# Modulation columns at the end of a panel, two accumulators in place of four, and a one-row matmul

## The chip, the core and the metric

The kernel runs on one core of one Trainium2 chip. It is a hand-scheduled program for that core's engines: TensorE (PE), VectorE (DVE), ScalarE (ACT), GpSimd (POOL) and SyncE (SP), which issues the transfers. The metric is the device time of one execution in microseconds; the median over several executions is compared. The time before is 4087.64 us, the median of 3 runs.

## The reference, cut to what matters

Two transformer blocks run one after the other on 256 tokens of width 1024. The first has two layers; each begins with a modulation of its input by a vector c:

```
c_act = silu(c)
for l in range(2):
    mod = c_act @ ada_w[l] + ada_b[l]                 # 1024 -> 6144
    sh1, sc1, gt1, sh2, sc2, gt2 = split(mod, 6)
    h = rms_norm(x, norm_mix[l]) * (1 + sc1) + sh1
    x = x + gt1 * hybrid_mixer(h, w_in[l], ...)       # begins with h @ w_in[l], 7696 columns
    h = rms_norm(x, norm_ffn[l]) * (1 + sc2) + sh2
    x = x + gt2 * (swiglu(h) if l == 0 else moe_swiglu(h))
```

The second block is another mixer (state space, dilated attention, attention to a memory), and then PEER: each token scores 128 x 128 experts by the sum of two scores, takes the best 16 for each of 8 heads, and mixes rows of two tables of 16384 rows with gate times gelu:

```
i1, i2, gate = top 16 of pairs of keys                # per token and head
out = sum over (i1, i2) of gate * gelu(h . down[i1, i2]) * up[i1, i2]
```

The kernel builds the gates as a dense grid: for each token, a 128 x 128 matrix that is the sum over 128 choices of onehot(i1) * gate times onehot(i2).

## The kernel before

Everything is a sequence of stages. In a stage each engine has its own list of instructions in a fixed order, and the lists meet only through semaphores: `wait_ge` stops an engine until a count is reached, and all that stands behind it on that engine waits too.

`project` (stage "projections0" and "projections1" for the two layers) multiplies h by w_in. The weight comes in 15 panels of 512 columns (2 MB each). SP loads panel i into a ring of R = 3 slots; ACT rounds it into `high` (two buffers, two halves of a panel each, line 387); DVE makes the rest, `low`, as ring minus high, in place in the ring (line 429, two halves). PE then does 96 matmuls of 256 columns for a panel (line 374): four column blocks j, eight row blocks c, and three products each. Within j = 0, PE waits before c = 0 for the first half of `low`, and before c = 4 for the second. ACT may overwrite a `high` buffer once PE has finished the panel two before, so ACT and DVE prepare panel i + 1 while PE works on panel i. ACT copies each finished panel out of PSUM (line 421). Panels 0 to 5 also get a convolution on DVE and ACT, up to DVE's step 7.

`ModulationSums` runs beside it and works out the part of `mod` that is not yet needed: 8 jobs, each a 1024 x 512 piece of ada_w, for each layer. A job is 4 units; a unit is one transfer of 512 KB into one of four buffers (`branch_out`) and two operations on DVE, each of which adds 128 rows times c_act into an accumulator of 128 x 512 (line 605 for the first of a job, line 608 for the other seven). When the 8 operations of job n are done, `column(n)` on PE sums the accumulator over its 128 partitions: 4 matmuls with one moving column, written as 8 passes (line 628). The list `steps` says how many units DVE does in its step i, after it has made `low` of panel i:

```
steps = [3, 2, 0, 0, 0, 0, 0, 0, 4, 4, 4, 4, 4, 4, 3]
def loads(s):   for u in units of step s: SP waits made >= 2*(u-4)+2; loads unit u
def chunk(n,c): if c == 0 and n >= n_acc: dve.wait_ge(turned, n - n_acc + 1)
def units(s):   for u in units of step s: DVE waits for unit u; chunk(u // 4, 2*(u % 4) + e), e = 0, 1
def columns(s): for n in range(upto[s] // 4, upto[s + 1] // 4): column(n)   # upto: running sum of steps
def column(n):  pe.wait_ge(made, 8*n + 8); 4 matmuls; the last one raises `turned`
```

`n_acc` is the number of accumulators. So unit 8 (the first of job 2) is the last of step 8, unit 12 (job 3) the last of step 9, and so on to unit 28 (job 7), the last of step 13. PE calls `columns(i - 1)` in panel i: column 0 falls in panel 2, column 1 in panel 9, column 2 in panel 10, up to column 6 in panel 14; column 7 comes behind panel 14. SP's list alternates: the ring load of panel i + 3 (which waits until panel i is done), then `loads(i + 2)`.

`peer_scores` splits h into high and low and recasts three tables (identity, ones, iota) to the matmul's type on DVE (line 2683). `peer_grid` goes over 64 groups of four tokens. For each, PE writes iota minus i2 into PSUM with two matmuls of 512 columns (lines 2894 and 2895; the second one adds iota / 128 over 128 rows of ones), ACT squares it (2860) and turns it into the one-hot `second` (2868), DVE makes `first`, onehot(i1) times gate, with four operations (2878), PE multiplies first by second (four matmuls, 8 passes, line 2907), and DVE multiplies the result into the grid of gelus (2886). DVE may be two groups ahead in `first`, PE three in the distances.

Of the kernel before, what the change touches and what calls it, by code (L numbers as in the profile page):

```python
# [19 lines left out]
ALU = mybir.AluOpType  # L20
# [3 lines left out]
P = 128  # L24
# [289 lines left out]
def project(k, name, src, norm, parts, h, dest, ahead=R, conv=None, extra=None):  # L314
# [6 lines left out]
    with ExitStack() as ctx:  # L321
# [7 lines left out]
        with k.stage(name) as st:  # L329
# [29 lines left out]
            @block.tensor  # L359
            def _(pe):  # L360
                nm.sums(pe)
                for i, (g, blk) in enumerate(panels):
                    if i >= R:
                        pe.wait_ge(copied, i - R + 1)
                    hi = high[:, i % H].rearrange("p (c n) -> p c n", c=KC)
                    lo = k.low[:, g % R].rearrange("p (c n) -> p c n", c=KC)
                    for j in range(4):
                        for c in range(KC):
                            if i == 0 and j == 0:
                                pe.wait_ge(nm.split, c + 1)  # L370
                            if j == 0 and c % 4 == 0:
                                pe.wait_ge(low_made, 2 * i + c // 4 + 1)
                            for n, (w, x) in enumerate(((hi, nm.high), (hi, nm.low), (lo, nm.high))):
                                mm = pe.matmul(half(k.ps, 4 * (g % R) + j), w[:, c, j * P:(j + 1) * P], x[:, c],  # L374
                                               start=(c == 0 and n == 0), stop=(c == KC - 1 and n == 2))
                        if extra is not None and j == 0:
                            extra.columns(pe, i - 1)
                    mm.then_inc(k.used, 1)
                if extra is not None:
                    extra.columns(pe, n_all - 1)  # L380

# [75 lines left out]
def row_bc(ap, n):  # L457

    return ap.unsqueeze(1).to_broadcast([ap.shape[0], n, ap.shape[1]])
# [2110 lines left out]
PEER_RAW, PEER_HIGH, QUAD = 6, 3, 4  # L2570
# [65 lines left out]
def peer_scores(k, m):  # L2636

    H = PH
    qt, kn, kt, sc = m.qt, m.kn, m.kt, m.sc
    with k.stage("peer_scores") as st:  # L2640
        block = st.block
        in_keys, turned, moved, scored, scores_out, h_made, h_split = st.signals(7)

        @block.gpsimd
        def _(pool):
            st.clear_last(pool)

        @block.sync
        def _(sp):
            sp.dma_start(kn[:], k.a["peer_sub_keys_2"][0].rearrange("h c k d -> k (h c) d")).then_inc(in_keys, 16)  # L2650
            for n in range(PEER_RAW):
                m.load(sp, n)

        def four(b):
            return k.ps[:, b:b + 4, :].rearrange("p b (e t) -> p (b e) t", e=4)

        @block.tensor
        def _(pe):
            pe.wait_ge(in_keys, 16)
            for n in range(2 * H):  # L2660
                mm = pe.transpose(four(0)[:, n], kn[:, n], k.ident)
            mm.then_inc(turned, 1)
            pe.wait_ge(moved, 1)
            for i in range(TT):
                for n in range(2 * H):
                    mm = pe.matmul(four(4 * (1 - i))[:, n], qt[:, n, i * P:(i + 1) * P], kt[:, n], start=True, stop=True)
                mm.then_inc(scored, 1)

        @block.scalar
        def _(act):  # L2670
            act.activation(m.h_high[:], k.h, ACT.Copy).then_inc(h_made, 1)
            act.wait_ge(turned, 1)
            act.activation(kt[:], four(0), ACT.Copy).then_inc(moved, 1)
            for i in range(TT):
                act.wait_ge(scored, i + 1)
                act.activation(sc[:, i], four(4 * (1 - i)), ACT.Copy).then_inc(scores_out, 1)

        @block.vector
        def _(dve):
            dve.wait_ge(h_made, 1)  # L2680
            dve.tensor_tensor(m.h_low[:], k.h, m.h_high[:].bitcast(F32), ALU.subtract).then_inc(h_split, 1)
            for dst, src, scale in ((m.ident, k.ident, 1.0), (m.ones, k.ones, 1.0), (m.iota, k.iota, 1.0 / P)):
                dve.tensor_scalar(dst[:], src, scale, None, ALU.mult).then_inc(h_split, 1)


def peer_values(k, m):
# [153 lines left out]
def peer_grid(k, m):  # L2840
# [5 lines left out]
    with k.stage("peer_grid") as st:  # L2846
# [41 lines left out]
        @block.tensor  # L2888
        def _(pe):
            def distance(n):  # L2890
                if n >= 4:
                    pe.wait_ge(squared, n - 3)
                out = k.ps[:, 4 + n % 4, :]
                pe.matmul(out, m.ident[:], col_bc(m.i2_minus[:, n * QUAD:(n + 1) * QUAD], NK), start=True, stop=False)
                pe.matmul(out, m.ones[:], row_bc(m.iota[:], QUAD), start=False, stop=True).then_inc(apart, 1)
            distance(0)
            distance(1)
            distance(2)
            for n in range(N):
                if n + 3 < N:  # L2900
                    distance(n + 3)
                pe.wait_ge(made_first, QUAD * n + QUAD)
                pe.wait_ge(made_second, n + 1)
                if n >= 4:
                    pe.wait_ge(weighed, n - 3)
                for q in range(QUAD):
                    mm = pe.matmul(k.ps[:, n % 4, q * NK:(q + 1) * NK], m.first[:, n % 4, q], m.second[:, n % 4, q], start=True, stop=True)
                mm.then_inc(multiplied, 1)
# [164 lines left out]
def program(nc, a, out):  # L3073
    with ExitStack() as ctx:
# [3 lines left out]
        for l in range(L):  # L3078
            with ExitStack() as lc:
                if l == 0:  # L3080
                    first_modulation(k)
                k.o = k.sb(f"branch_out{l}", [P, 16, T], ctx=lc)[:]
                k.proj = k.sb(f"projected{l}", [P, NBLK1, T], ctx=lc)[:]
                with ExitStack() as pc:
                    extra = ModulationSums(k, k.sb(f"modulation_sums{l}", [P, 4, 512], ctx=pc),
                                           k.o.rearrange("p (u e) t -> p u (e t)", u=4).rearrange("p u (e n) -> p u e n", e=2),
                                           [(l, j) for j in range(FIRST_JOBS, 12)], [3, 2, 0, 0, 0, 0, 0, 0, 4, 4, 4, 4, 4, 4, 3])
                    project(k, f"projections{l}", k.xT, (k.mod[:, l, 8:16], k.mod[:, l, 0:8]), [(f"in_a{l}", 8, 0), (f"in_b{l}", 7, 32)],
                            k.h, k.proj, conv=(0, 6, f"conv{l}", None), extra=extra)
                delta_rule(k, l)  # L3090
                stick_breaking(k, l)
                s = k.start
                branches(k, f"branches{l}", [([(s[f"up_dn{l}"], None), (s[f"up_dn{l}"] + 1, None)], 0),
                                             ([(s[f"up_sb{l}"], 4)], 8)], (GD0, GS0), s[f"out{l}"], k.mod[:, l, 16:24],
                         0)
# [69 lines left out]
```

## Time and profile before

| | us |
|---|---|
| median of 3 runs | 4087.64 |
| lowest, highest | 4078.25, 4089.33 |
| the profiled execution, its own time | 4078.25 |
| its span in the profile | 4076.3 |
| PE busy with matmuls | 3675.6 (90% of the span) |
| DVE busy | 2452.4 (60%) |
| ACT busy | 1851.7 (45%) |
| mean granted clock of TensorE | 0.918 |
| a ring load of 2 MB of w_in, issue to landing, median of 48 | 8.6 |

The span is the time from the first to the last instruction of the profiled execution; 1.95 us of its own time lie around it. Busy time is a sum over stages with different limits. Overlapping passes of PE are counted once. A line of a timeline gives the start, the duration, the engine, the source line, the operation, what it writes and reads, its shape and the count; in square brackets stands how long the engine sat idle before it, and what released it.

### The profile page before, as it was taken

How to read it: one execution, taken by the hardware profiler on the slowest of the kernel's cores; microseconds unless marked ns; L12 is line 12 of the kernel's file. 1: busy time of each engine (PE TensorE's matmuls, PEld its weight loads, DVE VectorE, ACT ScalarE, POOL GpSimd, SP SyncE). 2: the span in 40 equal slices, each digit the busy share in tenths (PEclk: the TensorE clock that was granted, in tenths of full speed). 3: DMA queues.
4: the chain of work that ended last, by engine and by line, in shares of the span. 5: the costliest groups of instructions: out<-in, count | busy, mean ns of one | idle time of the engine just before them, and what ended most of it. 6: DMA issues, size and time to landing. Idle time of an engine off the chain costs nothing. (4 is left out here: it accounts for less than half of the span.)

```text
span 4076.3 us, 54661 instructions
## 1 busy us (share of the span) xinstructions
PE 3675.6 (90%) x21553; PEld 3184.2 (78%) x21553; DVE 2452.4 (60%) x3041; ACT 1851.7 (45%) x1978; POOL 53.4 (1%) x27
## 2 busy tenths in 40 slices
PE   5988789989887789999999996898578899999999
PEld 4978569989785657778777776797357899987887
DVE  5847225558462358888888873353423488676665
ACT  3522513445215056667677662353231344464554
POOL 0000000000000000000000000000000000000000
PEclk7988789989797799999999998898679899999999
DMA  6740036548300259999999982253003355512554
GB/s 223 260 158 6 1 115 223 200 171 281 111 1 21 83 191 361 362 363 366 361 361 362 361 308 93 104 186 114 6 5 130 119 181 181 181 62 93 193 193 160
DMA packets 296869, 739.06 MB, mean 181 GB/s; under 512 B 17449, under 2 KB 17904, under 8 KB 291312
## 3 DMA queue, kind: packets, MB, share of 16 engines
q1 hardware_dynamic: 296688, 736.60, 51.2%
q8 instruction: 119, 1.95, 0.2%
q14 instruction: 62, 0.51, 0.0%
HBM read 735.50 MB, written 1.05 MB: 181 GB/s over the span
## 5 line engine op out<-in xcount | busy, mean ns | idle before, releaser
L1877 DVE TENSOR_TENSOR weight_ring_low<-weight_ring,weights_high 128x2048 fp32r<-128x2048 f32 x336 | 773.3, 2343 | 149.3 <-ACT weights_high L1823 149.3
L1823 ACT ACTIVATE weights_high<-weight_ring 128x2048 fp32r<-128x2048 f32 x336 | 618.3, 1908 | 7.1 <-DMA weight_ring<-in_moe_w 7.1
L374 PE MATMUL psum_all<-h_high_projections,high_projections 128*128 128x256 f32 x1536 | 438.3, 285 | 25.5 <-DVE h_low_projections L309 25.4
L374 PE MATMUL psum_all<-h_low_projections,high_projections 128*128 128x256 f32 x1536 | 434.0, 283 | 0.0
L374 PE MATMUL psum_all<-h_high_projections,weight_ring_low 128*128 128x256 f32 x1536 | 433.6, 282 | 0.0
L1765 PE MATMUL psum_all<-weights_high,expert_in_turn_high 128*128 128x512 f32 x896 | 359.8, 402 | 17.7 <-DVE weight_ring_low L1877 11.6
L1765 PE MATMUL psum_all<-weights_high,expert_in_turn_low 128*128 128x512 f32 x896 | 356.7, 398 | 0.0
L1765 PE MATMUL psum_all<-weight_ring_low,expert_in_turn_high 128*128 128x512 f32 x896 | 352.1, 393 | 0.0
L374 PEld LDWEIGHTS psum_all<-h_high_projections,high_projections 128*128 128x128 f32 x1536 | 292.1, 190 | 30.1 <-DVE h_low_projections L309 30.0
L2714 PE MATMUL psum_all<-peer_h_high,expert_rows_high 128*128 128x256 f32 x1024 | 291.1, 284 | 5.0 <-DVE expert_rows_low L2762 5.0
L374 PEld LDWEIGHTS psum_all<-h_low_projections,high_projections 128*128 128x128 f32 x1536 | 293.7, 191 | 0.0
L374 PEld LDWEIGHTS psum_all<-h_high_projections,weight_ring_low 128*128 128x128 f32 x1536 | 293.3, 191 | 0.0
L2714 PE MATMUL psum_all<-peer_h_low,expert_rows_high 128*128 128x256 f32 x1024 | 290.7, 284 | 0.0
L2714 PE MATMUL psum_all<-peer_h_high,expert_rows_low 128*128 128x256 f32 x1024 | 290.7, 284 | 0.0
L429 DVE TENSOR_TENSOR weight_ring_low<-weight_ring,high_projections 128x2048 fp32r<-128x2048 f32 x96 | 215.8, 2287 | 122.8 <-ACT high_projections L387 122.8
L2736 ACT ACTIVATE expert_rows_high<-expert_rows 128x1024 fp32r<-128x1024 f32 x128 | 135.3, 1058 | 193.0 <-PE psum_all L2714 190.9
L1765 PEld LDWEIGHTS psum_all<-weights_high,expert_in_turn_high 128*128 128x128 f32 x896 | 168.8, 188 | 61.7 <-issue 20.7
L2762 DVE TENSOR_TENSOR expert_rows_low<-expert_rows,expert_rows_high 128x1024 fp32r<-128x1024 f32 x128 | 156.6, 1225 | 98.6 <-ACT expert_rows_high L2736 96.7
L2714 PEld LDWEIGHTS psum_all<-peer_h_high,expert_rows_high 128*128 128x128 f32 x1024 | 197.6, 193 | 5.4 <-DVE expert_rows_low L2762 5.4
L1765 PEld LDWEIGHTS psum_all<-weight_ring_low,expert_in_turn_high 128*128 128x128 f32 x896 | 168.8, 188 | 40.3
L2714 PEld LDWEIGHTS psum_all<-peer_h_low,expert_rows_high 128*128 128x128 f32 x1024 | 197.6, 193 | 0.0
L2714 PEld LDWEIGHTS psum_all<-peer_h_high,expert_rows_low 128*128 128x128 f32 x1024 | 197.5, 193 | 0.0
(572 smaller groups left out, 7633.2 us busy)
## 6 DMA issues: line engine op xcount, KB each, us to landing
weight_ring<-in_moe_w SPq DMA_DIRECT2D x336, 1024.0 KB, 5.1
weight_ring<-in_w_in SPq DMA_DIRECT2D x48, 2048.0 KB, 8.6
expert_rows<-in_peer_down SPq DMA_DIRECT2D x128, 512.0 KB, 3.3
expert_rows<-in_peer_up SPq DMA_DIRECT2D x128, 512.0 KB, 3.3
weight_ring<-in_ffn_halves SPq DMA_DIRECT2D x42, 1024.0 KB, 6.1
branch_out<-in_ada_w SPq DMA_DIRECT2D x64, 512.0 KB, 9.8
weight_ring<-in_w_out SPq DMA_DIRECT2D x6, 2048.0 KB, 7.8
weight_ring<-in_ada_w SPq DMA_DIRECT2D x4, 2048.0 KB, 11.6
```

Source lines behind the costliest of these rows:

```text
L374: mm = pe.matmul(half(k.ps, 4 * (g % R) + j), w[:, c, j * P:(j + 1) * P], x[:, c], start=(c == 0 and n == 0), stop=(c == KC - 1 and n == 2))
L429: dve.tensor_tensor(k.low[:, g % R, part], k.ring[:, g % R, part], high[:, i % H, part].bitcast(F32), ALU.subtract).then_inc(low_made, 1)
L1765: mm = pe.matmul(k.ps[:, q, :], x[:, c], w[:, c], start=(c == 0 and n == 0), stop=(c == KC - 1 and n == 2))
L1823: act.activation(high[:, q, h * HALF:(h + 1) * HALF], k.ring[:, q, h * HALF:(h + 1) * HALF], ACT.Copy).then_inc(high_made[q], 1)
L1877: dve.tensor_tensor(k.low[:, q, part], k.ring[:, q, part], high[:, q, part].bitcast(F32), ALU.subtract).then_inc(low_made[q], 1)
L2714: mm = pe.matmul(half(k.ps, 2 * (s % 3)), w, x[:, c], start=(c == 0 and q == 0), stop=(c == KC - 1 and q == 2))
L2736: act.activation(m.high[:, n % PEER_HIGH], m.raw[:, n % PEER_RAW], ACT.Copy).then_inc(high_made, 1)
L2762: dve.tensor_tensor(m.low[:, n % PEER_RAW], m.raw[:, n % PEER_RAW], m.high[:, n % PEER_HIGH].bitcast(F32), ALU.subtract).then_inc(low_made, 1)
```

## The change

Four edits. (1) In `project`, `extra.columns(pe, i - 1)` moves from behind block j = 0 of panel i to behind its last block, after the matmul that raises `used`. (2) The stage's accumulators go from 4 to 2, so `n_acc` is 2. (3) The recast of the three tables is a copy instead of a multiplication, and iota is no longer divided by 128. (4) In `peer_grid`, the second matmul of a distance contracts over one row of ones and of iota instead of over 128.

```
@@ project @@
                             for n, (w, x) in enumerate(((hi, nm.high), (hi, nm.low), (lo, nm.high))):
                                 mm = pe.matmul(half(k.ps, 4 * (g % R) + j), w[:, c, j * P:(j + 1) * P], x[:, c],
                                                start=(c == 0 and n == 0), stop=(c == KC - 1 and n == 2))
-                        if extra is not None and j == 0:
-                            extra.columns(pe, i - 1)
                     mm.then_inc(k.used, 1)
+                    if extra is not None:
+                        extra.columns(pe, i - 1)
                 if extra is not None:
                     extra.columns(pe, n_all - 1)
@@ peer_scores @@
-            for dst, src, scale in ((m.ident, k.ident, 1.0), (m.ones, k.ones, 1.0), (m.iota, k.iota, 1.0 / P)):
-                dve.tensor_scalar(dst[:], src, scale, None, ALU.mult).then_inc(h_split, 1)
+            for dst, src in ((m.ident, k.ident), (m.ones, k.ones), (m.iota, k.iota)):
+                dve.tensor_copy(dst[:], src).then_inc(h_split, 1)
@@ peer_grid, distance @@
-                pe.matmul(out, m.ones[:], row_bc(m.iota[:], QUAD), start=False, stop=True).then_inc(apart, 1)
+                pe.matmul(out, m.ones[0:1], row_bc(m.iota[0:1], QUAD), start=False, stop=True).then_inc(apart, 1)
@@ program @@
-                    extra = ModulationSums(k, k.sb(f"modulation_sums{l}", [P, 4, 512], ctx=pc),
+                    extra = ModulationSums(k, k.sb(f"modulation_sums{l}", [P, 2, 512], ctx=pc),
```

## Rows read from the trace of the kernel before

**Rows 1.** The page's head: the span and the number of instructions.

```profile
span 4076.3 us, 54661 instructions
```

**Rows 2.** Busy time by stretch: second half of the projections, layer 0, layer 1.

```profile
core 0: us, PE busy (x) PEld busy (x) DVE busy (x) ACT busy (x) POOL busy (x), PEclk, DMA share, GB/s
176.90:250.10 73.20, 73.20 (x627) 73.20 (x626) 53.80 (x55) 24.19 (x16) 0.00 (x0) 1.00 0.90 318
977.20:1050.40 73.20, 73.20 (x627) 73.20 (x625) 54.11 (x56) 24.17 (x17) 0.00 (x0) 1.00 0.90 317
```

**Rows 3.** Timeline of DVE while PE works on panels 8 and 9, layer 0.

```profile
175.84 4.82 DVE L608 SCALAR_TENSOR_TENSOR modulation_sums<-branch_out,c_act,modulation_sums 128x512 f32<-128x512 f32 x6 [1.31 <-DMA branch_out<-in_ada_w]
180.58 0.48 DVE L605 TENSOR_SCALAR modulation_sums<-branch_out,c_act 128x512 f32<-128x512 f32 x1
181.10 0.75 DVE L608 SCALAR_TENSOR_TENSOR modulation_sums<-branch_out,c_act,modulation_sums 128x512 f32<-128x512 f32 x1
181.77 4.49 DVE L429 TENSOR_TENSOR weight_ring_low<-weight_ring,high_projections 128x2048 fp32r<-128x2048 f32 x2
```

**Rows 4.** Timeline of ACT: panels copied out as they end, layer 0.

```profile
165.62 1.03 ACT L421 ACTIVATE projected<-psum_all 128x1024 f32<-128x1024 f32 x1 [5.44 <-PE psum_all L374]
...
176.93 1.03 ACT L421 ACTIVATE projected<-psum_all 128x1024 f32<-128x1024 f32 x1 [6.67 <-PE psum_all L374]
...
189.13 1.03 ACT L421 ACTIVATE projected<-psum_all 128x1024 f32<-128x1024 f32 x1 [7.57 <-PE psum_all L374]
```

**Rows 5.** Timeline of PE around column 1 and the start of panel 10.

```profile
179.56 0.95 PE L628 MATMUL psum_all<-tables,modulation_sums 128*128 128x1 f32 x8
...
188.81 0.28 PE L374 MATMUL psum_all<-h_high_projections,weight_ring_low 128*128 128x256 f32 x1
188.93 0.28 PE L374 MATMUL psum_all<-h_high_projections,high_projections 128*128 128x256 f32 x1
```

**Rows 6.** Timeline of all engines at the end of that stage.

```profile
249.94 0.94 PE L628 MATMUL psum_all<-tables,modulation_sums 128*128 128x1 f32 x8
...
250.93 0.64 DVE L637 TENSOR_TENSOR mod<-psum_all,param_cols 128x4 f32<-128x4 f32 x8 [9.95 <-PE psum_all L628]
```

**Rows 7.** DVE's halves of a panel, by source line.

```profile
L429 DVE TENSOR_TENSOR weight_ring_low<-weight_ring,high_projections x96: 2279/2285/2294, 60.1 to 2789.7; 128x2048 fp32r<-128x2048 f32 x96
```

**Rows 8.** Timeline of PE: three restarts after a hole, elsewhere in the kernel.

```profile
72.42 0.58 PE L374 MATMUL psum_all<-h_high_projections,high_projections 128*128 128x256 f32 x1 [2.18 <-DVE h_low_projections L309]
...
78.67 0.28 PE L374 MATMUL psum_all<-h_high_projections,high_projections 128*128 128x256 f32 x1
...
833.26 0.58 PE L1558 MATMUL psum_all<-ffn_hidden_high,ffn_high 128*128 128x256 f32 x1 [3.42 <-DVE weight_ring_low L1609]
...
833.85 0.41 PE L1558 MATMUL psum_all<-ffn_hidden_high,weight_ring_low 128*128 128x256 f32 x1
834.06 0.41 PE L1558 MATMUL psum_all<-ffn_hidden_high,ffn_high 128*128 128x256 f32 x1
...
1377.63 2.64 PE L709 MATMUL psum_all<-sq_norm_ffn,tables 128*128 128x256 f32 x11 [3.34 <-ACT sq_norm_ffn L701]
```

**Rows 9.** Busy time by stretch, after two of those restarts.

```profile
833.00:837.00 4.00, 3.74 (x20) 3.74 (x21) 0.66 (x2) 1.91 (x1) 0.00 (x0) 0.58 0.23 98
...
1377.60:1382.00 4.40, 3.72 (x16) 2.96 (x16) 0.42 (x1) 2.97 (x5) 0.00 (x0) 1.00 0.02 4
```

**Rows 10.** Busy time of a stretch of peer_grid, columns as in rows 2.

```profile
3604.00:3640.00 36.00, 35.73 (x231) 27.50 (x229) 36.00 (x112) 25.67 (x46) 0.00 (x0) 1.00 0.00 1
```

**Rows 11.** peer_grid between 3610 and 3690 us, by line and form.

```profile
L2907 PEld LDWEIGHTS psum_all<-peer_second,peer_first 128*128 128x128 f32 x395 | 47.8, 191 | 21.2 <-DVE peer_first L2878 21.2
...
L2895 PE MATMUL psum_all<-peer_iota,peer_ones 128*128 128x512 f32 x49 | 19.3, 395 | 0.0
```

**Rows 12.** Timeline: the recast in peer_scores, and one-row matmuls in peer_mix.

```profile
3201.47 0.22 DVE L2683 TENSOR_SCALAR peer_iota<-tables 128x128 fp32r<-128x128 f32 x1
...
3704.70 7.19 PE L2941 MATMUL psum_all<-tables,zero_row 1*128 1x512 f32 x8 [3.31 <-POOL zero_row L2926]
```


## The prediction

> **What bounds the kernel now.** I read the page first: a span of 4076.3 us [rows 1], of which PE is busy 90% (the table). That names an engine, not a place, so I took the stretches that the four edits touch, one by one. A row of such a stretch gives for each engine the busy time and the number of instructions, then TensorE's granted clock (1.00 is 2.4 GHz, 0.50 is 1.2 GHz) and the DMA share. From panel 8 to the end of the projections PE is busy 73.20 of 73.20 us at clock 1.00, in layer 0 and in layer 1 alike [rows 2]: this stretch is PE's, to the last tenth. DVE is busy 54 of the 73 us there. That looks like plenty of room, but a share does not say when DVE works. So the third view is DVE's timeline [rows 3], the fourth the ends of panels as ACT sees them [rows 4], the fifth PE around a column [rows 5]. A panel without a column takes 176.93 - 165.62 = 11.31 us, one with a column 189.13 - 176.93 = 12.20 us [rows 4], so a column costs PE 0.89 us. peer_grid is the other way round: DVE is busy 36.00 of 36.00 us [rows 10].
>
> **Edits 1 and 2 together: where the accumulator is asked for, and where it comes free.** With two accumulators the first operation of job n waits until column n - 2 is done. Only steps 8 to 13 matter, since job 1 has a free one. Job 2 (step 8) asks for column 0, which PE did in panel 2: no wait. Job 3 is unit 12, the last unit of DVE's step 9, and asks for column 1. DVE is at that unit at 180.58 us (line 605, the row that opens a job) [rows 3]. Edit 1 puts column 1 behind panel 9, and panel 9 ends at 188.93, where panel 10 starts now [rows 5]. So DVE waits 8.4 us there, where it has four accumulators and no wait today. What is queued behind it on DVE is `low` of panel 10, now made from 181.77 [rows 3], and PE waits for that. The same holds for job 4 (step 10, column 2, panel 11 late), job 5 (step 11, panel 12), job 6 (step 12, panel 13) and job 7 (step 13, panel 14): five stalls in a layer, ten in all. It locks itself in: each panel ends later, and so does the column that DVE waits for.
>
> One stall, step by step. Panel 9 has the same work, 96 matmuls and a column, so it still ends at 188.93. The column now stands last and starts 0.89 earlier, at 188.04; its block lasts 0.95 us [rows 5], so it is done at 188.98. DVE follows a column by 0.05 us (the column at 249.94 lasts 0.94, DVE starts at 250.93) [rows 6]: 189.03. The two operations of unit 12 take 181.77 - 180.58 = 1.19 us [rows 3]: 190.22. The first half of `low` takes 2.28 us [rows 7]: 192.50, and I give PE the same 0.05 to follow: 192.55 instead of 188.93, a hole of 3.62 us. Then 12 matmuls at 0.118 us each (11.31 / 96) bring PE to 193.97. The second half is ready at 190.22 + 4.49 [rows 3] + 0.05 = 194.76: a second hole of 0.79. Together 4.41 us for each stall, and the period of a panel goes from 12.20 to 16.61 us. 10 x 4.41 = **44.1 us**.
>
> Nothing covers it: PE has no idle time in these stretches. Behind DVE's wait nothing else falls late. Units 13 to 15 follow `low` of panel 10 (4.8 us for three units, as the six operations at 175.84 [rows 3]) and are done near 199.5, before the next column at 205.6 (188.98 + 16.61). SP waits for unit 12 before it loads unit 16, and behind that stands the ring load of panel 12. It goes out at 190.2 and lands some 10 us later (8.6 is the median, in the table), while ACT wants it only when panel 10 ends, near 205. ACT's rounding needs only `used`, which is raised ahead of the column. Columns moved: 16, at 0.89 before and after, nothing gained or lost. Column 7 and the end of the stage stay as they are relative to each other [rows 6].
>
> **What the clock adds to a stall.** A hole of this kind can cost clock as well. After the hole of 3.42 us before 833.26, in the same kind of stream, matmuls follow at 0.21 us [rows 8], and the granted clock is 0.58 over four microseconds [rows 9], so about 3.4 us of them at 1.2 GHz. After the hole of 3.34 us before 1377.63 [rows 8] the clock stayed at 1.00 [rows 9]. The low matmuls after 72.42 lasted until 78.67, 6.3 us [rows 8]. At low clock the 12 matmuls ahead of the second half take 2.55 us where 2.21 are free, so 0.3 is lost, and half of every further microsecond at low clock. That gives nothing if the clock holds, 0.7 with 3.4 us low, and 2.2 with 6.3 us low (3.7 more at 44%, since 0.12 takes the place of 0.21). I take 0.5, between the two restarts with the nearest holes, and with it the slower first matmul after a hole. 10 x 0.5 = **5 us**, with ends of 0 and 22. The Trainium skill, "TensorE: Matmul & The Clock Gate", section "HAM oscillation", holds that a wait between bursts of matmuls that comes back each round makes every burst start at half clock. By it all ten stalls would pay 0.7 or more, 51 us or more with the holes; the two restarts in the trace go one for it and one against.
>
> **Edit 4, one row in place of 128.** The matmul at line 2895 takes 395 ns and streams the same 512 columns. In peer_grid PE waits for DVE: 21.2 us in 80 us are idle before `first` is ready [rows 11], with DVE busy without a break [rows 10]. A cheaper matmul gives nothing; even if it cost nothing, DVE sets the pace. A dearer one has 21.2 / 49 groups = 0.43 us of room for each. The nearest one-row rows are 8 passes in 7.19 us, 0.90 each, at clock 0.50 and in another mode [rows 12]. I take 0, since that row is far off in clock; the upper end is (0.90 - 0.24 - 0.43) x 64 = 15 us, with 0.24 as an estimate of what the matmul holds PE for today: twice the 0.12 us at which matmuls of 256 columns follow each other [rows 5]. The Trainium skill, same page, section "Why this matters for your kernels", says that a matmul over 32 rows takes as long as one over 128; by it, too, the term is 0, and no run here shows one row at 2.4 GHz yet.
>
> **Edit 3.** Three operations of 0.22 us [rows 12] become copies. No instruction is recorded as waiting for line 2683. Bounds: 0, or at most 0.66 us gained; I take 0.
>
> **Sum.** 44.1 + 5 + 0 + 0 = 49 us. Against the profiled execution, 4078.25 us (1.95 around its span), that is 4127. This execution is the fastest of three and 9.4 below the median, so against the median of 4087.64 it is **4137 us**.
>
> **The rivals.**
> *A. Each restart is cold for as long as the longest seen.* 4.4 + 2.2 for each stall, 66 us: 4154. For it: 72.42 to 78.67 [rows 8], and by the page's rule above every burst starts cold. Against: that restart came out of a stretch that was low already.
> *B. The one-row matmul slows peer_grid.* 15 us on top of 49: 4152. For it: [rows 12]. Against: the same 512 columns, and 0.43 us of room.
> *C. No wait arises.* If a column came before DVE asks again, all edits are free: 4087.6. Against: 180.58 in [rows 3] and 188.93 in [rows 5]. It decides if DVE reaches the job's first operation 8.4 us later than it does.
> *D. Faster.* If DVE, not PE, set the pace of these panels, PE would idle at every boundary, and a column there would be free, where inside block j = 0 it costs 0.89. 16 x 0.89 = 14 us gained: 4073. The point is again a DVE later by 8.4 us or more. Against: PE busy 73.20 of 73.20 [rows 2].
>
> **How the numbers follow.** The stall as worked out 0.81, A 0.09, B 0.04, C 0.04, D 0.02. A measurement tells this kernel from no change at about 0.3%, 12 us. The stalls, A and B are slower: 0.94; C is the same, 0.04; D faster, 0.02. The range: at the low end the holes alone on the profiled execution, 4078.25 + 44 = 4122, less a little for a stall that is partly covered: 4119. At the high end A on the median, 4154, and a little for the highest of the runs: 4157. Both ends lie on one side, so this is also the likeliest case's own range.
>
> **What the changed kernel's profile would show.** PE waits before line 374 for `low` (line 429) of panels 10 to 14 in both layers, 10 times about 3.6 us and 10 times about 0.8. DVE waits at line 605 for PE's column, five times a layer, 8.4 us the first time and about 6 later (205.6 less 199.5). Panel ends are 16.6 us apart from panel 10 on, 12.20 before. In peer_grid DVE stays busy without a break and the stage keeps its length. The prediction is wrong if DVE does not wait at line 605, if PE has other cover in that stretch, or if peer_grid gets longer.

## The result and the profile after

The changed kernel takes 4224.70 us, the median of 4 runs (4219.86 to 4232.13), where the kernel before takes 4084.41 (4 runs, 4078.25 to 4089.33): 1.0346 times as long, with an interval of 1.0323 to 1.0369. That is 140 us more, where 49 us were forecast with a range that ended at 4157. All five executions lie above 4219. The profiled execution took 4238.30 us, with a span of 4236.4 and a mean granted clock of 0.896 (0.918 before).

**The projections.** The stalls stand where they were forecast. These are the waits of layer 0 in that stretch (total, times, longest); layer 1 has 38.0 and 18.7 us, again five times each:

```profile
DVE modulation_sums L605 <- PE psum_all L628: 37.7, 5, 8.4
...
PE psum_all L374 <- DVE weight_ring_low L429: 18.7, 5, 3.7
```

DVE's timeline, which answers to [rows 3]: unit 12, now after a wait of 8.44 us, and behind it the two halves of `low`.

```profile
188.58 0.49 DVE L605 TENSOR_SCALAR modulation_sums<-branch_out,c_act 128x512 f32<-128x512 f32 x1 [8.44 <-PE psum_all L628]
189.10 0.75 DVE L608 SCALAR_TENSOR_TENSOR modulation_sums<-branch_out,c_act,modulation_sums 128x512 f32<-128x512 f32 x1
189.77 4.49 DVE L429 TENSOR_TENSOR weight_ring_low<-weight_ring,high_projections 128x2048 fp32r<-128x2048 f32 x2
```

PE's timeline, which answers to [rows 5]: column 1, the hole, and the first matmuls of panel 10 at low clock (0.21 us apart) until 197.4, where they follow at 0.12 again:

```profile
187.53 0.95 PE L628 MATMUL psum_all<-tables,modulation_sums 128*128 128x1 f32 x8
192.21 0.55 PE L374 MATMUL psum_all<-h_high_projections,high_projections 128*128 128x256 f32 x1 [3.73 <-DVE weight_ring_low L429]
192.55 0.42 PE L374 MATMUL psum_all<-h_low_projections,high_projections 128*128 128x256 f32 x1
...
197.25 0.35 PE L374 MATMUL psum_all<-h_high_projections,weight_ring_low 128*128 128x256 f32 x1
197.44 0.28 PE L374 MATMUL psum_all<-h_high_projections,high_projections 128*128 128x256 f32 x1
```

ACT's copies of finished panels, which answer to [rows 4]. From panel 9 to the last one, 277.36 - 187.72 = 89.64 us, where five panels with a column took 5 x 12.20 = 61.0 before. So five stalls cost 28.6 us, and 28.2 in layer 1. The panels end 17.4 to 18.7 us apart; 16.6 was forecast.

```profile
187.72 1.02 ACT L421 ACTIVATE projected<-psum_all 128x1024 f32<-128x1024 f32 x1 [6.67 <-PE psum_all L374]
...
206.12 1.02 ACT L421 ACTIVATE projected<-psum_all 128x1024 f32<-128x1024 f32 x1 [13.78 <-PE psum_all L374]
...
277.36 1.02 ACT L421 ACTIVATE projected<-psum_all 128x1024 f32<-128x1024 f32 x1 [17.72 <-PE psum_all L374]
```

Busy time by stretch, columns as in [rows 2]. The first two rows begin at the first and the last restart of layer 0 and answer to [rows 9], the others are peer_grid and answer to [rows 10]:

```profile
192.20:196.50 4.30, 4.29 (x20) 4.30 (x21) 4.16 (x4) 0.14 (x1) 0.00 (x0) 0.50 1.03 384
...
263.10:269.00 5.90, 5.90 (x28) 5.90 (x28) 5.62 (x6) 0.00 (x0) 0.00 (x0) 0.50 0.44 163
3661.50:3665.30 3.80, 3.00 (x9) 1.34 (x8) 2.95 (x12) 2.18 (x5) 0.00 (x0) 1.00 0.41 141
3665.30:3700.00 34.70, 34.70 (x112) 25.07 (x111) 17.80 (x52) 13.07 (x24) 0.00 (x0) 0.50 0.00 1
3700.00:3860.00 160.00, 160.00 (x514) 116.65 (x515) 87.71 (x256) 56.23 (x101) 0.00 (x0) 0.50 0.00 1
```

Over the first 3.5 to 5.9 us after each of the ten restarts the granted clock is 0.50 to 0.59, so each stall is a hole and a slow stretch. In eight of them matmuls are 0.21 us apart from the start; after 210.60 and 1019.56 they first follow at 0.12, and the clock falls half a microsecond in. The pace of 0.12 is back 2.9 to 5.9 us after the restart.

**peer_grid.** From its first matmul to the first of line 2941 it takes 202.4 us, 107.3 before (3597.4 to 3704.7). [rows 10] had DVE busy without a break and the clock at 1.00; now the clock is 0.50 in the two stretches from 3665.30 to 3860, 194.7 us, and PE is busy for all of them. The timeline shows a group at either clock. A matmul's own duration overlaps the next, so read the distances between starts:

```profile
3662.34 0.46 PE L2894 MATMUL psum_all<-peer_second_list,peer_ident 128*128 128x512 f32 x1 [0.80 <-PEq L231]
...
3662.73 0.18 PEld L2895 LDWEIGHTS psum_all<-peer_iota,peer_ones 1*128 1x128 f32 x1 [0.23 <-issue]
3662.73 0.50 PE L2895 MATMUL psum_all<-peer_iota,peer_ones 1*128 1x512 f32 x1
...
3667.65 0.77 PE L2894 MATMUL psum_all<-peer_second_list,peer_ident 128*128 128x512 f32 x1
...
3668.35 0.28 PEld L2895 LDWEIGHTS psum_all<-peer_iota,peer_ones 1*128 1x128 f32 x1 [0.44 <-issue]
3668.35 0.79 PE L2895 MATMUL psum_all<-peer_iota,peer_ones 1*128 1x512 f32 x1
...
3669.07 2.08 PE L2907 MATMUL psum_all<-peer_second,peer_first 128*128 128x128 f32 x8
...
3670.80 0.77 PE L2894 MATMUL psum_all<-peer_second_list,peer_ident 128*128 128x512 f32 x1
```

A group takes 3670.80 - 3667.65 = 3.15 us, where it took 1.62 before. Now DVE waits for PE in 63 of the 64 groups, and the one-row weight load has idle time of its own before it ("issue": nothing that the profile shows held it):

```profile
DVE pair_grid L2886 <- PE psum_all L2907: 89.8, 63, 2.5
PEld psum_all L2895 <- issue: 27.2, 64, 0.4
```

The sum on the profiled executions: 28.6 + 28.2 in the projections, 95.1 in peer_grid, 151.9 together of 4238.3 - 4078.3 = 160. The other 8 lie in stages that no edit touches. The largest piece is between 2492.6 and 3201.2 us of before, which now takes 725.0 us in place of 708.6, at a mean granted clock of 0.81 in place of 0.84; other stages give some of that back.

### The profile page after: what moved, and what is told of

Read it like the earlier page. It is cut to its first block and busy times, and to the rows that moved or that the text cites. A ratio compares the mean times of both kernels' runs of the same rounds, so it can differ in the third digit from the quotient of the medians.

```text
span 4236.4 us, 54665 instructions
## 1 busy us (share of the span) xinstructions
PE 3801.3 (90%) x21553; PEld 3272.0 (77%) x21553; DVE 2458.3 (58%) x3041; ACT 1851.6 (44%) x1978; POOL 53.4 (1%) x27
## 5 line engine op out<-in xcount | busy, mean ns | idle before, releaser
L374 PE MATMUL psum_all<-h_high_projections,high_projections 128*128 128x256 f32 x1536 | 448.9, 292 | 62.9 <-DVE weight_ring_low L429 37.3
L374 PE MATMUL psum_all<-h_low_projections,high_projections 128*128 128x256 f32 x1536 | 444.3, 289 | 0.0
L374 PEld LDWEIGHTS psum_all<-h_high_projections,high_projections 128*128 128x128 f32 x1536 | 301.2, 196 | 68.0 <-issue 37.9
L374 PEld LDWEIGHTS psum_all<-h_high_projections,weight_ring_low 128*128 128x128 f32 x1536 | 304.5, 198 | 0.0
L374 PEld LDWEIGHTS psum_all<-h_low_projections,high_projections 128*128 128x128 f32 x1536 | 302.4, 197 | 0.0
L421 ACT ACTIVATE projected<-psum_all 128x1024 f32<-128x1024 f32 x48 | 49.3, 1026 | 350.0 <-PE psum_all L374 350.0
```

Source lines behind the costliest of these rows:

```text
L421: act.activation(dest[:, blk:blk + 4], out, ACT.Copy).then_inc(copied, 1)
```

## The experiments

Each ratio is against the kernel before, from runs on the same chip; the stage is peer_grid, from its first matmul to the first of line 2941, in the profiled execution.

| kernel | median us | ratio (interval) | stage us | its clock |
|---|---|---|---|---|
| before | 4079.6 to 4084.4 | 1 | 107.3 | 1.00 |
| after | 4224.70 | 1.0346 (1.0323 to 1.0369) | 202.4 | 0.50 after 3 us |
| edits 1, 2 | 4137.51 | 1.0147 (1.0129 to 1.0166) | 107.3 | 1.00 |
| edit 1 | 4081.59 | 1.0002 (0.9987 to 1.0018) | 107.3 | 1.00 |
| edit 2 | 4084.07 | 1.0005 (0.9990 to 1.0019) | 107.3 | 1.00 |
| edit 1, 3 accumulators | 4081.12 | 0.9995 (0.9983 to 1.0006) | 107.2 | 1.00 |
| one row | 4178.00 | 1.0244 (1.0224 to 1.0264) | 200.6 | 0.50 after 4 us |
| 32 rows | 4175.83 | 1.0243 (1.0211 to 1.0274) | 200.6 | 0.50 after 4 us |
| 64 rows | 4094.09 | 1.0033 (1.0014 to 1.0051) | 122.4 | 0.50 for 17 us |
| one row in groups 32 to 63 | 4084.33 | 1.0005 (0.9989 to 1.0022) | 108.8 | 1.00 |
| one row in groups 0 to 7 | 4090.46 | 1.0013 (0.9996 to 1.0031) | 116.1 | 0.50 for 17 us |
| one row in groups 3 to 63 | 4095.17 | 1.0026 (1.0013 to 1.0039) | 113.7 | 1.00 |
| one row, first matmul three times | 4112.59 | 1.0070 (1.0044 to 1.0096) | 142.7 | 1.00 |
| 128 rows, first matmul three times | 4089.66 | 1.0017 (1.0006 to 1.0028) | 117.7 | 1.00 |
| 128 rows, 127 of them zeros | 4079.16 | 0.9991 (0.9976 to 1.0005) | 107.3 | 1.00 |
| 128 rows in line 2941 | 4073.74 | 0.9973 (0.9962 to 0.9985) | 107.3 | 1.00 |

**Edits 1 and 2 alone**

```
-                        if extra is not None and j == 0:
-                            extra.columns(pe, i - 1)
                     mm.then_inc(k.used, 1)
+                    if extra is not None:
+                        extra.columns(pe, i - 1)
...
-    extra = ModulationSums(k, k.sb(f"modulation_sums{l}", [P, 4, 512], ctx=pc),
+    extra = ModulationSums(k, k.sb(f"modulation_sums{l}", [P, 2, 512], ctx=pc),
```

> Edits 1 and 2 alone (columns behind the panel, two accumulators), peer_grid as before. Theory S (the stalls cost what the trace of the changed kernel shows, 28.5 us in layer 0 and 28.2 in layer 1): 50 to 57 us slower than before, and peer_grid takes 104 us with clock 1.00. Rival R (the two halves of the change act on each other, for instance the stalls move something that lets the clock fall in peer_grid): 100 us or more slower, with peer_grid low.

Measured: 57.7 us between the medians. The two stretches of projections and one of peer_grid:

```profile
188.10:276.00 87.90, 69.23 (x507) 69.04 (x507) 50.33 (x50) 18.76 (x13) 0.00 (x0) 0.86 0.61 216
1014.00:1104.00 90.00, 71.34 (x528) 71.15 (x528) 50.32 (x50) 19.77 (x14) 0.00 (x0) 0.87 0.61 212
3641.00:3743.00 102.00, 99.31 (x632) 75.61 (x631) 101.54 (x315) 70.34 (x128) 0.00 (x0) 1.00 0.01 4
```

PE is busy 69 of 88 us, where it had no idle time in [rows 2]; peer_grid is as before. From panel end to panel end the two layers are 28.6 and 28.2 us longer than before, 56.8 together, so the projections account for the 58 us. (The profiled execution was the fastest of the five, 17 us under their median; executions of the kernel before alone range from 4073.34 to 4096.44.)

**Edit 4 alone**

```
-  ... (m.iota, k.iota, 1.0 / P)
+  ... (m.iota, k.iota, 1.0 / 1)
-  pe.matmul(out, m.ones[:], row_bc(m.iota[:], QUAD), start=False, stop=True).then_inc(apart, 1)
+  pe.matmul(out, m.ones[0:1], row_bc(m.iota[0:1], QUAD), start=False, stop=True).then_inc(apart, 1)
```

> Edit 4 alone (one row in place of 128 in the second matmul of a distance, iota not divided). Theory G (the one-row matmul alone does it): peer_grid takes 200 us at clock 0.50, 90 to 96 us slower than before. Rival R (it needs the other edits): within 10 us of before.

Measured: 98 us between the medians, and the whole of it in one stage:

```profile
3597.80:3601.50 3.70, 3.66 (x11) 1.80 (x12) 3.17 (x12) 2.50 (x5) 0.00 (x0) 1.00 0.47 144
3601.50:3790.00 188.50, 188.50 (x601) 135.96 (x599) 102.30 (x298) 67.08 (x121) 0.00 (x0) 0.50 0.00 1
```

58 and 98 make 156; the two together measure 140. The intervals in microseconds (53 to 68, 91 to 108, and 132 to 151 for both) leave room for the 16 between. In the profiled executions the pieces add up: 56.8 for edits 1 and 2, 93.3 in peer_grid for edit 4, and 56.8 and 95.1 in the kernel with all edits. So no sign of an interaction is left.

**Edit 1 alone, edit 2 alone, and three accumulators.** The moved column with 4 accumulators; the column in its old place with 2; the moved column with 3.

> Edit 1 alone (columns behind the panel, four accumulators). The theory of the prediction: DVE never asks for an accumulator in vain, no idle time of PE in the projections, within 3 us of before. Rival (a column between two panels is dear in itself, since the next panel's first weights can't be loaded behind it): up to 14 columns times some tenths of a microsecond, 5 to 10 us slower.

> Edit 2 alone (two accumulators, columns still behind the first block of a panel). DVE asks for the accumulator of job 3 at 180.58 us and column 1 ends at 180.51, so the wait is near zero in the first round. Theory S: DVE waits at most about 1 us in each of ten steps, PE has 4 us of room for `low`, so within 3 us of before. Rival (any wait for an accumulator locks itself in): 10 us or more slower.

> Edit 1 with three accumulators instead of two, peer_grid as before. Theory S: job n then waits for column n - 3, which ended a panel earlier, so DVE never waits and the time is that of before within 3 us. Rival (what costs is one accumulator fewer than the panel's rhythm needs, at any number under four): a part of the 56 us remains, 10 us or more slower.

None of the three can be told from no change. With edit 1 alone PE has no idle time at all in layer 0:

```profile
176.90:250.10 73.20, 73.20 (x627) 73.20 (x626) 54.02 (x55) 24.88 (x17) 0.00 (x0) 1.00 0.90 319
```

With edit 2 alone DVE does wait for the column, in layer 0 for 2.6 us in three waits (2.2 in three in layer 1), and none reaches PE:

```profile
DVE modulation_sums L605 <- PE psum_all L628: 2.6, 3, 1.2
```

With three accumulators that wait is gone and PE is busy 73.20 of 73.20. So the stall needs both edits: the column a panel late, and a ring too short to bridge it.

**One row late, one row early.** Only the groups named use one row; they take its weights from a second table of ones. In the other groups the ones are divided by 128 instead of iota, which gives the same sum.

```
+ rows = slice(0, 1) if n >= 32 else slice(0, P)      # late;  early: n < 8
+ pe.matmul(out, (m.one_row if n >= 32 else m.ones)[rows], row_bc(m.iota[rows], QUAD), start=False, stop=True)
```

> One row only in groups 32 to 63 of peer_grid, 128 rows in groups 0 to 31 (ones divided by 128 there instead of iota). Theory S (the clock falls only because the stage begins with distances alone, and one-row groups keep it low but don't bring it down): the second half stays at clock 1.00 and about 1.65 us a group, within 6 us of before. Theory F (one-row groups bring it down wherever they begin): the second half takes 3.15 us a group as in the changed kernel, 32 x (3.15 - 1.62) = 49 us slower.

> One row only in groups 0 to 7 of peer_grid, 128 rows from group 8 on. Theory T (the clock comes back as soon as 128-row groups run): 8 x 1.5 = 12 us and up to 7 us for the return, 12 to 20 us slower. Rival L (once low, also groups of 128 rows stay low): a group at 1.2 GHz takes at least 2 x 0.43 + 8 x 0.21 = 2.5 us, so 55 to 65 us slower.

Neither median can be told from before, so both readings rest on the profiled executions. Late, 32 one-row groups cost 1.5 us in the stage, and the clock never falls. A one-row group at 2.4 GHz:

```profile
3690.01 0.46 PE L2894 MATMUL psum_all<-peer_second_list,peer_ident 128*128 128x512 f32 x1
...
3690.40 0.18 PEld L2896 LDWEIGHTS psum_all<-peer_iota,peer_one_row 1*128 1x128 f32 x1 [0.23 <-issue]
3690.40 0.50 PE L2896 MATMUL psum_all<-peer_iota,peer_one_row 1*128 1x512 f32 x1
3690.82 0.97 PEld L2908 LDWEIGHTS psum_all<-peer_second,peer_first 128*128 128x128 f32 x8 [0.24 <-issue]
3690.82 1.16 PE L2908 MATMUL psum_all<-peer_second,peer_first 128*128 128x128 f32 x8
...
3691.74 0.46 PE L2894 MATMUL psum_all<-peer_second_list,peer_ident 128*128 128x512 f32 x1
```

It takes 3691.74 - 3690.01 = 1.73 us instead of 1.62. The one-row load and the 128-row load behind it both start only when the matmul ahead is issued (0.23 and 0.24 idle), so PE needs 0.39 + 0.42 us for the pair where it needed 0.30 + 0.23 (before, between the starts at 3600.76, 3601.06 and 3601.29, where PE waits for nothing), and 0.92 us for the product where it needed 0.81 (3601.29 to 3602.10). That is 0.39 more on 1.34. Before, PE took 1.62 because it waited for DVE, so 0.28 was free and 0.11 comes through. (Over 31 groups that makes 3.4 us; the stage then ends 8.25 us after its last distance begins, in place of 10.05.) Early, the same instructions bring the clock down 3.1 us into the stage:

```profile
3609.50:3612.60 3.10, 3.06 (x8) 1.44 (x8) 3.05 (x12) 1.89 (x4) 0.00 (x0) 1.00 0.45 172
3612.60:3623.00 10.40, 10.40 (x33) 7.41 (x34) 5.14 (x16) 4.51 (x9) 0.00 (x0) 0.50 0.01 2
...
3629.70:3722.00 92.30, 90.15 (x576) 68.93 (x576) 91.91 (x282) 61.90 (x111) 0.00 (x0) 1.00 0.00 1
```

It is back 17.1 us later, 2.4 us after the first distance with 128 rows. The stage is 8.8 us longer, less than the 12 to 20 expected, since the next groups catch up at 1.34 us each. The same one-row code thus has two paces: 1.73 us at high clock and 3.15 at low. What decides is whether the clock falls at the stage's beginning, where the first four distances follow each other with no product between.

**Fewer rows by halves: 32 and 64**

```
-  m.ones[:],    row_bc(m.iota[:], QUAD)
+  m.ones[0:32], row_bc(m.iota[0:32], QUAD)      # and 0:64; iota / 32 and / 64
```

> 32 rows in place of 128 (iota / 32). Theory of few rows: the clock falls as with one row, 80 to 95 us slower. Rival (only a single row does it): the clock holds, within 6 us of before.

> 64 rows in place of 128 (iota / 64). Theory W (a weight load over fewer than 128 rows is not taken ahead of the matmul before it, and that thins the beginning of the stage enough for the clock to fall): as with 32 rows, 85 to 95 us slower, the hole of 0.44 us ahead of each such load. Rival P (what counts is how many rows work): 64 rows keep the clock, and what is left is the load's 0.1 us a group, 5 to 10 us slower.

32 rows are one row over again:

```profile
3597.50:3788.00 190.50, 190.50 (x608) 137.96 (x608) 103.07 (x301) 68.38 (x123) 0.00 (x0) 0.50 0.00 1
```

64 rows lose the clock at the same place, but in the profiled execution it comes back by itself after 17.0 us and stays. The stage is 15.1 us longer, between the 5 to 10 and the 85 to 95 of the two expectations:

```profile
3604.90:3621.90 17.00, 17.00 (x54) 12.19 (x55) 8.69 (x26) 6.86 (x14) 0.00 (x0) 0.50 0.01 1
3621.90:3721.00 99.10, 99.07 (x581) 72.81 (x580) 97.33 (x283) 62.45 (x113) 0.00 (x0) 1.00 0.00 1
```

All three have the load that isn't taken ahead (0.23 us idle at 2.4 GHz, 0.44 at 1.2), and 64 rows go at 1.73 us a group too. So that exposed load alone does not explain the 93 us; what differs between 32 and 64 rows is only whether the clock comes back.

**Is it the clock? The first matmul of each distance issued three times, with one row and with 128.** This adds 128 matmuls of 512 columns whose result is overwritten.

```
+ for _ in range(2):
+     pe.matmul(out, m.ident[:], col_bc(m.i2_minus[:, n * QUAD:(n + 1) * QUAD], NK), start=True, stop=True)
  pe.matmul(out, m.ident[:], col_bc(m.i2_minus[:, n * QUAD:(n + 1) * QUAD], NK), start=True, stop=False)
```

> Edit 4 alone, and each distance's first matmul (128 rows, 512 columns) issued three times instead of once: the same result with 128 more matmuls on PE. Theory C (the loss of the changed kernel is the clock's): the clock stays at 1.00, a group takes about 1.34 + 0.3 + 2 x 0.22 = 2.1 us, peer_grid 135 us: 30 us slower than before, but 60 us faster than with edit 4 alone, with more work. Rival N (the one-row matmul is slow by itself and the clock follows): 3.15 + 2 x 0.43 = 4.0 us a group, 150 us slower than before.

> The kernel before with each distance's first matmul issued three times, 128 rows everywhere: the counterpart of e10. Theory C: PE becomes the bound at 1.34 + 0.44 = 1.78 us a group in place of 1.62, 10 us slower than before; e10's 33 us are these 10 and 0.3 to 0.36 us a group for a weight load that is not taken ahead. Rival: as slow as e10, so that the row count costs nothing at 2.4 GHz.

With one row and 128 matmuls more, the kernel is 65 us faster than with one row alone (4112.59 against 4178.00), at clock 1.00 throughout:

```profile
3605.00:3740.00 135.00, 134.73 (x754) 97.81 (x753) 106.01 (x308) 68.97 (x124) 0.00 (x0) 1.00 0.00 1
```

A group takes 2.17 us. With 128 rows the extra matmuls cost 10.4 us in the stage, 1.78 a group. PE sets the pace in both, so their difference is the whole price of one row at 2.4 GHz: 25.0 us, 0.39 a group. With edit 4 alone 0.28 us of it would be hidden behind DVE and some 7 us in all be left; the rest of its 93 us is clock and not work.

**One row in all but the first three groups**

> One row in groups 3 to 63, 128 rows only in the three distances with which peer_grid begins (61 of 64 matmuls changed). Theory S (the clock falls only because of the stage's beginning, three distances in a row with half of their matmuls of one row; once the products run beside them one-row groups keep it): clock 1.00, 1.65 us a group, within 6 us of before. Rival F (in e8 the high clock was only inherited for half a stage): it falls within the stage and stays down, 60 to 94 us slower.

The edit is that of the late kernel with `n >= 3`. 61 of the 64 matmuls have one row, and the clock holds:

```profile
3595.00:3702.00 107.00, 106.98 (x629) 78.64 (x627) 105.69 (x308) 68.52 (x124) 0.00 (x0) 1.00 0.00 1
```

The stage is 6.4 us longer than before and 87 us shorter than with the same matmul in all 64. Three matmuls at its head make the difference. The median is 11 us above before (5 to 16), a little more than the 6 expected.

**128 rows of which 127 are zeros**

```
- (m.ones, k.ones, 1.0),                                (m.iota, k.iota, 1.0 / P)
+ (m.ones, k.ident[:, 0:1].to_broadcast([P, P]), 1.0),  (m.iota, k.iota, 1.0)
```

> The second matmul of a distance over 128 rows as before, but in its weights only row 0 holds ones and 127 rows hold zeros (iota not divided): the same arithmetic as one row, the same instruction as 128. Theory I (the instruction's row count does it): within 3 us of before, clock 1.00, 1.62 us a group. Rival Z (rows of zeros count as rows that do nothing): the clock falls, 90 us slower.

The same sum as with one row, in the old instruction: nothing can be told from before, and the clock is 1.00. It is the rows that the instruction names that count, and not whether its weights there are zeros.

**The same thing the other way round: 128 rows in line 2941.** peer_mix opens and closes its sums with one-row matmuls in a mode of two passes. Here they become 128-row matmuls in one pass, of zeros with ones.

```
- pe.matmul(k.ps[:, 4 + b, :], zrow[:], k.ones[0:1, 0:1].to_broadcast([1, 512]), start=first, ...)
+ pe.matmul(k.ps[:, 4 + b, :], m.zero[:], m.ones[:, 0:1].to_broadcast([P, 512]), start=first, ...)
```

> A version that should beat both: the kernel before, and the one-row matmuls that open and close the accumulation in peer_mix (line 2941, 16 passes, 7.2 us at the start and 4.8 at the end) as matmuls over 128 rows in the type that takes one pass. Theory: 8 passes of 0.43 us at 1.2 GHz or 0.22 at 2.4 in their place, 5.4 us less at the start and up to 3.9 at the end, 7 to 9 us faster, 0.2%. Rival (the start of the stage waits for DVE's first rows anyway, and the clock at the end gives nothing back): within 3 us.

It is 11 us faster than before (6 to 16), more than the 7 to 9 expected, and beats both kernels. The opening answers to [rows 12]: 3717.22 - 3710.38 = 6.84 us to the first matmul of line 2964, where it took 3717.98 - 3704.70 = 13.28. The closing takes 1.03 us instead of 4.81.

```profile
3710.38 2.08 PE L2941 MATMUL psum_all<-peer_ones,peer_zero 128*128 128x512 f32 x4 [3.31 <-POOL zero_row L2926]
...
3717.22 0.70 PE L2964 MATMUL psum_all<-expert_rows_high,peer_coef_high 128*128 128x512 f32 x2
```

```profile
4065.49 1.03 PE L2941 MATMUL psum_all<-peer_ones,peer_zero 128*128 128x512 f32 x4
```

Half the passes and all rows change together here, so how much is due to the rows is not separated.

## Why the prediction was wrong

**What bounds the kernel, and the place of the stalls: right.** The first wait at line 605 was forecast as 8.4 us and is 8.44 in layer 0 and 8.41 in layer 1, and it comes five times in each. The later ones are longer than "about 6" (6.92 to 8.33), since the panels' period was longer. Two slips do no harm: the stretch of [rows 2] begins at the end of panel 8 and holds panels 9 to 14, and 14 columns move, not 16, since column 7 of each layer stays.

**One stall, step by step: right in the first hole, wrong in what follows.** I had panel 10 start 3.62 us late; PE's idle time there is 3.73. The second hole of 0.79 does not occur, because PE is slow enough by then to arrive late.

**What the clock adds: mis-sized.** I took 0.5 us for each stall, between a restart that stayed high and one that fell. All ten fell. The ten stalls cost 56.8 us, of which the first holes are 37.4; the remaining 19.4 stand against 7.9 + 5 = 12.9 in my sum. (My upper end was also added up wrong: 0.3 and 44% of 3.7 make 1.9 us a stall, not 2.2.) After the first hole, 24 matmuls took 197.44 - 192.21 = 5.23 us instead of 2.83. The rule that I cited, the Trainium skill, "TensorE: Matmul & The Clock Gate", section "HAM oscillation", has every burst start cold after such a recurring wait. The trace agrees in eight of ten restarts; in the other two the clock falls half a microsecond in. Rival A had this mechanism and 66 us as its price, and the truth lies between. Even so the two edits' kernel, at 58 us, stands within my range. This error alone would not have broken the prediction.

**Edit 4: this step failed.** I wrote that a dearer matmul has 0.43 us of room in each group, took 0 for the term, and gave 15 us as its upper end. The runs show 93 us in the stage with this edit alone and 95 with all four. The sign of being wrong that I had named, a longer peer_grid, is there. Three things were wrong in the step.

First, the room. The 21.2 us in [rows 11] are idle time of the weight loader (PEld) and not room of PE. PE's own busy time, 35.73 of 36.00 in [rows 10], errs the other way and leaves none. The room is what lies between the pace that PE reaches where it waits for nothing, 1.34 us a group, and the 1.62 at which it ran: 0.28.

Second, the price of one row. The matmul is recorded at 0.50 us in place of 0.39 at 2.4 GHz, for 1, 32 and 64 rows alike. But a matmul of 128 rows is recorded longer too when its load is not taken ahead. The first row is from before, the other two from the kernel with 32 rows, where the load follows one of 32 rows:

```profile
3597.93 0.38 PE L2894 MATMUL psum_all<-peer_second_list,peer_ident 128*128 128x512 f32 x1
...
3594.37 0.19 PEld L2894 LDWEIGHTS psum_all<-peer_second_list,peer_ident 128*128 128x128 f32 x1 [0.24 <-issue]
3594.37 0.48 PE L2894 MATMUL psum_all<-peer_second_list,peer_ident 128*128 128x512 f32 x1
```

So the 0.1 us goes with the load and not with the rows of the matmul. The load itself takes the same 0.18 to 0.19 us with 1 and with 128 rows; what changes is that it isn't taken ahead. This part costs 0.39 us a group, and what comes through is 0.11 x 64 = 7 us (6.4 measured with one row in 61 groups), inside the bounds that I gave. The Trainium skill, "TensorE: Matmul & The Clock Gate", section "Why this matters for your kernels", says that a matmul over 32 rows takes as long as one over 128; no run here contradicts it, and the price comes from the exposed load. The Trainium skill, same page, section "LDWEIGHTS", has a load's time go by its columns and not its rows; the 0.18 to 0.19 us agree. The Trainium skill, same page, section "The mechanism", lets a load run ahead of matmuls in flight if it goes to rows that don't conflict or to the second weight buffer; no run here shows which of the two is missing.

Third, and worth 87 us: I took the clock of a stage as its circumstance and not as something that the edit sets. I had a row of one-row matmuls at clock 0.50 and put it aside as "far off in clock". Why the clock was low there, behind 3.31 us of idle time, that row alone does not tell. But the trace of before has one row at 2.4 GHz as well, at its very end, where I wrote that no run shows it. The same matmuls of line 2941 begin at full clock there, behind a long stream, and this is the load in front of one of them:

```profile
4066.34 4.81 PE L2941 MATMUL psum_all<-tables,zero_row 1*128 1x512 f32 x8
4067.30 0.18 PEld L2941 LDWEIGHTS psum_all<-tables,zero_row 1*128 1x128 f32 x1 [0.24 <-issue]
```

```profile
4066.30:4068.80 2.50, 2.50 (x7) 1.22 (x7) 0.00 (x0) 0.00 (x0) 0.00 (x0) 1.00 0.00 0
4068.80:4071.20 2.40, 2.35 (x3) 0.33 (x1) 0.00 (x0) 0.02 (x1) 0.00 (x0) 0.50 0.00 0
```

PE is busy 2.50 of 2.50 us at 1.00, and then the clock is 0.50 with PE still busy 2.35 of 2.40. So the row of before showed both halves: a load that is not taken ahead (0.24 idle at 2.4 GHz) and a clock that falls under a busy PE. With the clock at 0.50 a group of peer_grid needs 0.70 + 0.72 + 1.73 = 3.15 us of PE (the distances between starts above) and PE, not DVE, sets the pace: (3.15 - 1.62) x 61 = 93 us for the 61 groups at low clock. That product would have given 4137 + 93 = 4230 as a rival, near the 4224.70 that came. The 3.15 us are known only from the changed kernel; what before's rows could have given is the question.

**Edit 3: as forecast**, 0.22 us for each of the three before and after. **Rival B** had the right place with the wrong mechanism, at 4 in 100; its 15 us were built from the room and the row above. Rivals C and D did not occur. That the kernel came out slower, as forecast, owes more to edit 4 than to the stalls: 95 us against 57.

**What stays open.** It is shown that rows of the instruction, the first groups and the clock decide. It is not shown why the clock stays at 0.50 for the whole stage with 1 and 32 rows and returns with 64, when PE is recorded as busy in all three. Nor is it shown whether the clock falls because of the few rows or because of the exposed loads: every fall under a busy PE had both, and no run has few rows without exposed loads. Where the load is kept back, neither is it shown which property does it; before's line 2941, where one row follows one row, has the same 0.24, so a change of row count is not needed. The clock's course in a stage is read from one traced execution per kernel, though the medians of edit 4 and of 32 rows agree with it: their fastest executions (4170.96 and 4166.69) are 70 us above the slowest of before (4096.69).

## What to carry to other kernels

Before an edit makes a matmul "smaller", look at what it does to the clock of the stage, and price the stage at 1.2 GHz as a rival of its own; a stage that is bound by another engine at 2.4 GHz can be bound by TensorE at 1.2. A row that is "at another clock" is a finding to be explained before it is set aside. Take the room of PE from the pace that it reaches in a stretch where it waits for nothing, not from the idle time of its weight loads and not from its busy time.

## What the runs showed of the hardware

- The granted clock fell to 0.50 while PE was recorded as busy without a gap from the stage's first matmul on, in streams where every second matmul covered 1, 32 or 64 of 128 rows: 3 to 4 us into the stage, in each of the five kernels whose first distances were so. The three kernels that had one row only later, or extra 128-row matmuls, kept 1.00.
- The low clock then lasted under a busy PE: 194.7 us after, 188.5 with edit 4 alone, 190.5 with 32 rows, but 17.0 us with 64 rows and 17.1 where 128 rows followed.
- Zero weights did not lower it (107.3 us for the stage, clock 1.00).
- A load over 1, 32 or 64 rows showed idle time of 0.23 to 0.25 us before it at 2.4 GHz and 0.44 at 1.2, and so did a 128-row load behind it at 2.4 (0.24 to 0.25). With 128 rows throughout the loads of a distance showed none. The whole price was 0.39 us a group at 2.4 GHz (142.7 against 117.7 us for 64 groups).
